# First stage by two groups of feature tiles, both gate row sets in one stationary tile, pooling sums and v split moved, decay columns in one product

**Profile.** How to read it: one execution, slowest core, us unless ns; L and a number is a source line. 1 busy time by engine, 2 the same in 40 slices (tenths; PEclk the granted TensorE clock), 3 DMA queues, 4 the chain that set the end, 5 groups by cost and what they waited for, 6 DMA issues and landing times.

```text
span 1044.9 us, 13749 instructions
## 1 busy us (share of the span) xinstructions
PE 977.4 (94%) x4761; PEld 772.7 (74%) x4761; DVE 692.1 (66%) x948; ACT 443.9 (42%) x623; POOL 167.8 (16%) x212
## 2 busy tenths in 40 slices
PE   8799998999999999989999997899999999999983
PEld 5599996567777767856667876688888888888741
DVE  6679579124535455526458998876899954899638
ACT  2432221142534344222032022566888853688432
POOL 2323271401000000100003431111110101020030
PEclk9999988999999999999999998899999999999997
DMA  9986455420303020722335134995999978699583
GB/s 337 374 305 205 138 168 165 162 81 19 83 1 121 1 81 1 272 101 66 136 117 205 41 138 142 333 392 178 403 398 398 400 277 313 227 399 398 207 284 135
DMA packets 85253, 214.27 MB, mean 205 GB/s; under 512 B 7070, under 2 KB 7348, under 8 KB 85212
## 3 DMA queue, kind: packets, MB, share of 16 engines
q1 hardware_dynamic: 66000, 149.45, 39.0%
q0 software_dynamic: 14928, 49.56, 14.0%
q10 hardware_dynamic: 4284, 14.71, 3.7%
HBM read 190.58 MB, written 23.11 MB: 204 GB/s over the span
## 4 chain that ended last, share of the span: by engine, by line
PE 79%; DVE 9%; DMA 4%; ACT 3%; POOL 2%; SPq 2%; issue 1%; ACTq 0%; DVEq 0%; POOLq 0%
PE ps L1993 28%; PE ps L1747 25%; PE ps L1617 6%; PE ps L1733 6%; PE ps L1865 2%; DMA ring<-in_w_mod 1%; PE ps L1987 1%; SPq L539 1%; PE ps L1805 1%; PE ps L1718 1%; PE ps L1970 1%; ACT w_hi L844 1%; PE ps L1859 1%; PE ps L1854 1%; DMA R_h<-in_w_mod 1%
## 5 line engine op out<-in xcount | busy, mean ns | idle before, releaser
L1747 PE MATMUL ps<-w_hi,uT_hi 128*128 128x512 f32 x320 | 132.9, 415 | 10.8 <-DVE w_lo L1164 6.4
L1747 PE MATMUL ps<-w_lo,uT_hi 128*128 128x512 f32 x320 | 126.6, 396 | 0.0
L1164 DVE TENSOR_TENSOR w_lo<-ring,w_hi 128x1024 fp32r<-128x1024 f32 x52 | 61.8, 1221 | 44.4 <-ACT w_hi L844 43.4
L1747 PEld LDWEIGHTS ps<-w_hi,uT_hi 128*128 128x128 f32 x320 | 60.8, 190 | 27.8 <-issue 10.4
L1428 DVE TENSOR_TENSOR wa_lo<-ring,wa_hi 128x1024 fp32r<-128x1024 f32 x64 | 74.1, 1219 | 0.5
L1747 PEld LDWEIGHTS ps<-w_lo,uT_hi 128*128 128x128 f32 x320 | 60.6, 190 | 13.5
L909 ACT ACTIVATE R_x<-ps 128x512 f32<-128x512 f32 x30 | 17.9, 596 | 115.9 <-PE ps L1747 115.9
L844 ACT CAST w_hi<-ring 128x1024 fp32r<-128x1024 f32 x52 | 53.1, 1054 | 27.0 <-PE ps L1747 15.6
L1747 PE MATMUL ps<-w_hi,uT_lo_a 128*128 128x512 f32 x160 | 64.0, 400 | 0.0
L961 ACT CAST wa_hi<-ring 128x1024 fp32r<-128x1024 f32 x64 | 62.4, 1047 | 0.0
L1747 PE MATMUL ps<-w_hi,uT_lo_b 128*128 128x512 f32 x160 | 62.3, 389 | 0.0
(11 more groups left out here) (435 smaller groups left out, 2305.5 us busy)
## 6 DMA issues: line engine op xcount, KB each, us to landing
ring<-in_w_up SPq DMA_DIRECT2D x64, 512.0 KB, 8.8
ring<-in_w_in SPq DMA_DIRECT2D x11, 2048.0 KB, 9.0
R_d<-in_w_up SPq DMA_DIRECT2D x32, 512.0 KB, 10.8
R_p<-in_w_down SPq DMA_DIRECT2D x32, 512.0 KB, 9.4
R_h<-in_w_down SPq DMA_DIRECT2D x32, 512.0 KB, 10.0
y_slots<-R_m ACTq DMA_DIRECT2D x19, 512.0 KB, 6.2
ring<-in_w_mod SPq DMA_DIRECT2D x8, 1024.0 KB, 15.3
R_h<-in_w_mod POOLq DMA_DIRECT2D x16, 512.0 KB, 4.3
```

Of the source, the lines that this page charges most:

```text
L1164: tt(lo[:, at], weights(name)[:, at], hi[:, at].bitcast(F32), ALU.subtract).then_inc(S["w_split"], 1)
L1747: i = mm(out, parts(k)[a][:, tok(j)], w[b][:, k], start=(k == 0 and a + b == 0), stop=(k == KD - 1 and b == 1))
```

**Starting point.**

| what | value |
|---|---|
| median of 3 runs | 1052.96 us (1052.73 to 1056.37) |
| profiled execution | 1046.95 us |
| span of its profile | 1044.9 us |
| TensorE matmul busy | 977.4 us (94%) |
| VectorE busy | 692.1 us (66%) |
| ScalarE busy | 443.9 us (42%) |
| GpSimd busy | 167.8 us (16%) |
| mean granted TensorE clock | 0.972 |

**Computes.**

```python
# x: 128 context tokens and 512 latent tokens, D_MODEL = 1024, float32
x = LN(x)                                    # latents: plus a position embedding first
mod = silu(cond) @ w_mod + b_mod             # shift1, scale1, gate1, shift2, scale2, gate2; one row per condition
u = x * (1 + scale1) + shift1
z = u @ w_in                                 # q, k, v, o | i/f gates (16 columns) | fourier, pooling | 3 merge gates
# A: bidirectional chunked mLSTM: lf = log_sigmoid(f), running-max stabiliser, decays between chunks, then norm, sigmoid(o)
# B: Re(2-D DFT) of the 256 fourier channels
# C: pooled = mean over 2/4/8/16 positions of the 256 pooling channels, minus the token; per-group matrix
out = (ga * (A @ w_pa) + gb * (B @ w_pb) + gc * (C @ w_pc)) @ w_out
x = LN1(alpha * x + gate1 * out)
u2 = x * (1 + scale2) + shift2
x = LN2(alpha * x + gate2 * HierMoE(u2))     # 16 experts, top group, then top 2 in it
```

**Change tried.** The modulation chunks come in the order scale, shift of features 0 to 511, then scale, shift of features 512 to 1023, and transposes, affine, split and gate products go by these two groups; the context tiles no longer come last for both groups. The columns of both gate row sets stand in one stationary tile of 100 columns (the second set at 64) instead of two of 36. Of the padded pooling tiles only the borders are cleared, instead of the whole region. On GpSimd the sums of the pooling windows come after the loads of all 24 modulation pieces, their scaling and the subtraction after the stores of the folded rows. The split of v's weights comes after 14 pieces instead of 16. The decays are multiplied into a block by the selector on VectorE, and one product of a column of ones spreads them instead of eight.

```diff
@@ -115,13 +116,10 @@
     for c in range(4):
         fill(("mod", c), f"b{c % 2}")
         fill(("modcol", c), "b3")
-    for d in range(KD):
-        fill(("xT", d), ("p4", "p5", "p6", "p7")[d % 4])
-    for k in range(2):
-        fill(("xTc", k), ("p4", "p5")[k])
-    for r in range(2):
-        fill(("zg", r, 1), ("b0", "b1")[r])
-        fill(("zg", r, 0), ("b2", "b3")[r])
+    for n, (kind, i) in enumerate(X_ORDER):
+        fill((kind, i), ("p4", "p5", "p6")[n % 3])
+    fill(("zg", 1), "b2")
+    fill(("zg", 0), "p7")
     for m, part in enumerate(("fp", "k", "q")):
         for c in range(4):
             pair = ("b0", "b1") if c % 2 == 0 else ("b2", "b3")
...
@@ -179,6 +177,12 @@
 
 
 
+X_ORDER = [(kind, i) for k in range(2) for kind, i in [("xT", 4 * k + a) for a in range(4)] + [("xTc", k)]]
+
+
+def x_count(kind, i):
+
+    return X_ORDER.index((kind, i)) + 1
 UNITS = [(0, 0), (0, 1)] + [(j, d) for i in range(4) for d, j in ((0, 1 + i), (1, 4 - i))]
 FIRST_VISIT = [not any(UNITS[v][0] == UNITS[u][0] for v in range(u)) for u in range(len(UNITS))]
 
...
@@ -205,7 +209,7 @@
     def krows(w):
         return w[0].rearrange("(k p) n -> p k n", p=P)
 
-    mod_chunks = [ktiles(w_mod0, BW * i, BW) for i in (2, 3, 0, 1)]
+    mod_chunks = [ktiles(w_mod0, BW * i, BW) for i in (2, 0, 3, 1)]
     chunks = []
     mixer = [("fp", ktiles(w_in0, COL_FP, 512), ("fp", 3, 0)), ("k", ktiles(w_in0, COL_K, 512), ("k", 3, 0)),
              ("q", ktiles(w_in0, COL_Q, 512), ("q", 3, 0)), ("v", ktiles(w_in0, COL_V, 512), ("v", NT - 1)),
...
@@ -303,9 +307,9 @@
                                                           k_weighted[:, :, :].rearrange("p h t -> p (h t)")]
         u_lat = R_p[:, 0:3 * T_LAT].rearrange("p (b t) -> p b t", b=3)
         u_ctx = R_p[:, 3 * T_LAT:3 * T_LAT + KD * T_CTX].rearrange("p (k t) -> p k t", k=KD)
-        w_gates = R_h[:, 0:KD * 2 * ROWS].rearrange("p (k n) -> p k n", k=KD)
-        wg_hi = rounded("wg_hi", "R_h", 1400, KD * 2 * ROWS)
-        wg_lo = rounded("wg_lo", "R_h", 1400 + KD * 2 * ROWS, KD * 2 * ROWS)
+        w_gates = R_h[:, 0:KD * ROWS2].rearrange("p (k n) -> p k n", k=KD)
+        wg_hi = rounded("wg_hi", "R_h", KD * ROWS2, KD * ROWS2)
+        wg_lo = rounded("wg_lo", "R_h", 2 * KD * ROWS2, KD * ROWS2)
         zfT = R_m[:, 0:2 * T].rearrange("p (c t) -> p c t", c=2)
         pad0 = 2 * T
         zp_pad, sum_a, sum_b = (R_m[:, pad0 + i * 2 * PADW:pad0 + (i + 1) * 2 * PADW].rearrange("p (c t) -> p c t", c=2)
...
@@ -598,7 +603,7 @@
 
             cleared = Counted(pool, "cleared")
             cleared(nc.gpsimd.memset(cond[:], 0.0), wait=False)
-            cleared(nc.gpsimd.memset(R_h[:, 0:KD * 2 * ROWS], 0.0), wait=False)
+            cleared(nc.gpsimd.memset(R_h[:, 0:KD * ROWS2], 0.0), wait=False)
             cleared(nc.gpsimd.memset(w_pool_sb, 0.0), wait=False)
             cleared(nc.gpsimd.memset(gate_bias[0:ROWS, :], 0.0), wait=False)
             cleared(nc.gpsimd.memset(decays[:], 0.0), wait=False)
...
@@ -616,7 +621,7 @@
                 pool.wait_ge(S["wg_loaded"], 16)
                 for d in range(NDIR):
                     for s in range(2):
-                        at = s * ROWS + 32 * d
+                        at = 64 * s + 32 * d
                         nc.gpsimd.tensor_copy(w_gates[:, :, at:at + H], wg_raw[:, :, (2 * d + s) * H:(2 * d + s + 1) * H]
                                               ).then_inc(S["gates_placed"], 1)
                 take(pool, ("mod", 3))
...
@@ -641,11 +646,11 @@
                            decays[:].rearrange("p (a h) d -> p a (h d)", a=1).to_broadcast([P, 2 * (MAXT - NE), H * P])
                            ).then_inc(S["zeros_stored"], 16)
             pool.wait_ge(S["xn_ready"], NT)
-            zp_clear = nc.gpsimd.memset(R_m[:, pad0:pad0 + 6 * PADW], 0.0)
-            chain(zp_clear)
+            for c0, c1 in ((0, 8), (8 + T_CTX, 24 + T_CTX), (PADW - 8, PADW)):
+                chain(nc.gpsimd.memset(zp_pad[:, :, c0:c1], 0.0), wait=False)
+            chain(nc.gpsimd.memset(sum_a[:, :, 0:1], 0.0))
             for s in (1, 0):
-                take(pool, ("zg", 0, s))
-                take(pool, ("zg", 1, s))
+                take(pool, ("zg", s))
             load_mod_pieces(0, 3)
 
             def load_mod_bias(v):
...
@@ -664,30 +669,21 @@
                                    ).then_inc(S["mod_stored"], 16)
             load_mod_bias(0)
             load_mod_bias(2)
-            load_mod_pieces(3, 8)
+            load_mod_pieces(3, 11)
+            store_mod_row(0)
+            load_mod_pieces(11, 13)
+            pool.wait_ge(S["mod_stored"], 64)
+            load_mod_bias(1)
+            load_mod_pieces(13, 24)
             for c_ in (2, 3):
                 for s in (1, 0):
                     was_read(pool, ("fp", c_, s))
             nc_t = nc.gpsimd.tensor_tensor
             W = PADW
             chain(nc_t(sum_a[:, :, 1:W], zp_pad[:, :, 0:W - 1], zp_pad[:, :, 1:W], ALU.add))
-            load_mod_pieces(8, 10)
             chain(nc_t(sum_b[:, :, 2:W - 1], sum_a[:, :, 1:W - 2], sum_a[:, :, 3:W], ALU.add))
-            load_mod_pieces(10, 11)
             chain(nc_t(sum_a[:, 1, 4:W - 3], sum_b[:, 1, 2:W - 5], sum_b[:, 1, 6:W - 1], ALU.add))
-            load_mod_pieces(11, 12)
             chain(nc_t(sum_b[64:P, 1, 8:W - 7], sum_a[64:P, 1, 4:W - 11], sum_a[64:P, 1, 12:W - 3], ALU.add))
-            store_mod_row(0)
-            load_mod_pieces(12, 13)
-            pool.wait_ge(S["inv_loaded"], 16)
-            for s, (t0, n, c0) in enumerate(SEG):
-                chain(nc_t(sum_a[0:64, :, c0:c0 + n], sum_a[0:64, :, c0:c0 + n], inv_cnt[0:64, :, t0:t0 + n], ALU.mult))
-                chain(nc_t(sum_a[64:P, :, c0:c0 + n], sum_b[64:P, :, c0:c0 + n], inv_cnt[64:P, :, t0:t0 + n], ALU.mult))
-                load_mod_pieces(13 + s, 14 + s)
-            nc_t(sum_a[:, :, :], sum_a[:, :, :], zp_pad[:, :, :], ALU.subtract).then_inc(S["pooled_ready"], 1)
-            pool.wait_ge(S["mod_stored"], 64)
-            load_mod_bias(1)
-            load_mod_pieces(15, 24)
             take(pool, ("rowsum", 1))
             for g in range(4):
                 at = (g % 2) * BW
...
@@ -704,6 +700,11 @@
                 at = (g % 2) * BW
                 pool.dma_start(mod_rows[g // 2:g // 2 + 1, 4 * D + at:4 * D + at + BW], fold_mul[32 * g:32 * g + 1, :]).then_inc(S["mod_stored"], 16)
                 pool.dma_start(mod_rows[g // 2:g // 2 + 1, 3 * D + at:3 * D + at + BW], fold_add[32 * g:32 * g + 1, :]).then_inc(S["mod_stored"], 16)
+            pool.wait_ge(S["inv_loaded"], 16)
+            for t0, n, c0 in SEG:
+                chain(nc_t(sum_a[0:64, :, c0:c0 + n], sum_a[0:64, :, c0:c0 + n], inv_cnt[0:64, :, t0:t0 + n], ALU.mult))
+                chain(nc_t(sum_a[64:P, :, c0:c0 + n], sum_b[64:P, :, c0:c0 + n], inv_cnt[64:P, :, t0:t0 + n], ALU.mult))
+            nc_t(sum_a[:, :, :], sum_a[:, :, :], zp_pad[:, :, :], ALU.subtract).then_inc(S["pooled_ready"], 1)
             was_read(pool, ("U", 1))
             with nc.allow_non_contiguous_dma(reason="normaliser columns"):
                 for d in range(NDIR):
...
@@ -809,26 +810,31 @@
             for j in range(NT):
                 nc.scalar.activation(xn_tok[:, j], x_tok[:, j], ACT.Identity, bias=shift_mean[:, j:j + 1],
                                      scale=rstd[:, j:j + 1]).then_inc(S["xn_ready"], 1)
-            evict_mod(2)
-
-            for d in range(KD):
-                if d == 4:
-                    evict_mod(3)
-                if d % 4 == 0:
-                    was_read(act, ("modcol", 2 + d // 4))
+            def affine_latents(d):
+
                 take(act, ("xT", d))
                 if d >= 3:
-                    act.wait_ge(S["uT_ready"], d - 2)
+                    act.wait_ge(S["uT_ready"], x_count("xT", d - 3))
                 release(nc.scalar.activation(u_lat[:, d % 3], bank(gbank(("xT", d)))[:, 0:T_LAT], ACT.Identity,
                                              bias=affine1[:, 1, d, 1:2], scale=affine1[:, 0, d, 1:2]), ("xT", d))
 
-            for k in range(2):
+            def affine_context(k):
+
                 name = ("xTc", k)
                 take(act, name)
                 for d in range(4 * k, 4 * k + 4):
-                    i = nc.scalar.activation(u_ctx[:, d], bank(4 + k)[:, (d % 4) * P:(d % 4) * P + P], ACT.Identity,
+                    i = nc.scalar.activation(u_ctx[:, d], bank(gbank(name))[:, (d % 4) * P:(d % 4) * P + P], ACT.Identity,
                                              bias=affine1[:, 1, d, 0:1], scale=affine1[:, 0, d, 0:1])
                 release(i, name)
+            for k in range(2):
+                was_read(act, ("modcol", 2 * k + 1))
+                for d in range(4 * k, 4 * k + 4):
+                    affine_latents(d)
+                if k == 0:
+                    evict_mod(2)
+                affine_context(k)
+                if k == 0:
+                    evict_mod(3)
 
```

(125 more changed lines are left out.)

**Forecast.** TensorE was taken to set the time from the second half of the modulation weights on, except where it waits. Gains of 18 us, perhaps 1 to 2 from the clock, less 3, gave about 17: 1036 us, from 1029 to 1045.

**After the run.** Change in run time: -1.4%.

| | before | after |
|---|---|---|
| median of the timed executions | 1052.85 us (1049.53 to 1056.37, 4) | 1038.26 us (1035.16 to 1040.61, 4) |
| ratio, 95% interval | | 0.9859 [0.9818, 0.9900] |
| the profiled execution, its span | 1046.95, 1044.9 us | 1038.30, 1035.9 us |
| first product of the fourier and pooling projection | 60.0 us | 50.0 us |
| last q product starts | 145.4 us | 137.0 us |

The kernel became 14.6 us faster by the medians. The trace has 16.0 us of gain where the scan starts. Behind that point both programs are the same, and yet the two profiled executions differ there by 7.0 us the other way. The profiled execution of before, at 1046.95 us, is faster than every other execution of that kernel in this study (1049.53 to 1056.81), so the two spans, 9.0 us apart, understate the gain; the medians are the measure, and the marks in the table tell where it comes from.

The account below looks back on a forecast made before the run.

Parts of the forecast that it names:

- three gains: On TensorE: about 9.5 us at the gates, 3.2 us at the decay columns, 5.50 us at the split of v; together 18 us.
- The two main gains: The gates, about 9.5 us before the first projection, and the split of v, 5.50 us of TensorE waiting.
- the gates: Before the first projection: 48 of 96 gate products remain and a held VectorE cast shortens; start near 50, about 9.5 us gained.
- the decay columns: Ahead of v: 16 products of 3.55 us become one of about 0.3, so 3.2 us gained.
- the clock: In the gap ahead of v: TensorE's clock falls less, perhaps 1 to 2 us gained.
- Part of the cast's delay was to stay: Before the first projection: part of the delay from the VectorE cast held for 6.59 us remains; no size given.
- The last modulation chunk was to arrive as before: In the gate stage: the last chunk still arrives when it did, with the first projection expected to start near 50.
- The gain at the gates was to be kept through the projections: Behind the gates: TensorE is nearly always busy, so the about 9.5 us was counted fully towards the end.
- The split of v: Before the v products: split two pieces earlier, loads no longer behind pooling operations, so TensorE's 5.50 us wait goes.
- The deduction of 3 us: GpSimd's moved pooling work slows VectorE beside the last modulation pieces and comes closer to the pooling product: 3 us taken off.
- The whole gain was to reach the end: Behind the touched places: TensorE is nearly always busy, so about 17 us should reach the end of the kernel.

**Why the prediction was right, and which of its steps were not.**

The forecast was 1036 us, 17 less, by three gains, a little from the clock and a deduction; measured were 1038.26 us and 14.6 less. The two main gains came about by the waits and products that were named. The main cause of the outcome lies in two places of the first 160 us: TensorE does half as many gate products and no longer waits 4.5 us for a VectorE cast that a GpSimd memset held, so that the projection behind them starts at 50.0 us and not at 60.0; and it no longer waits 5.5 us for the split of v's weights behind a late load, so that, with 1.7 us from the shorter column products, v starts at 146.2 and not at 161.9. That the sum came near was in part luck: the gates, the decay columns and the clock gave about 3.5 us less than was put down for them, and the 3 us taken off for the moved pooling work were not lost.

- The gates: expected were about 9.5 us, from 48 products fewer and a VectorE cast that GpSimd's memset had held for 6.59 us. Measured were 10.0 us at the start of the projection. With the memset of the whole region put back alone, a cast took 6.06 us and the projection started at 55.2 us. With the two gate sets apart again it started at 59.8, about 2.5 us of it a bank wait that this experiment added and 1.3 us a lower clock behind that wait. With the kernel before and these two changes alone it started at 52.0, 1.5 us of it a lower clock, and the last q product at 137.3, against 137.0 in the changed kernel. The two groups of feature tiles, to which the forecast gave no price of their own, gave 0.3 us there, between two single traces. The Trainium skill, "SBUF — State Buffer", section "Who interferes with whom", says that a VectorE copy or cast can enter a mode that takes the port pair it shares with GpSimd, and that the engine that comes second is blocked for the whole instruction. By that rule a memset of GpSimd can hold a cast; the traces agree, with 6.06 us for a cast with the memset and 0.42 to 0.68 without.
- Two statements inside that step failed, in opposite directions. Part of the cast's delay was to stay: nothing stayed. The last modulation chunk was to arrive as before and so set the pace: it was multiplied at 38.41 and not at 35.26, without a wait for its load, behind work queued ahead of it on TensorE.
- The gain at the gates was to be kept through the projections. Of 10.0 us, 8.4 were left at the end of q: the first projection now starts before its own weights are split and waits 1.4 us for VectorE.
- The decay columns, 16 small products that spread the decays and became one: expected were 3.2 us. The decay products fell from 3.55 to 0.62 us, but the 40 column products ahead of them rose from 5.92 to 7.21 us, at a granted clock of 0.61 in place of 0.76, so that from the first of the 40 to the end of the decays it is 1.7 us less (147.02 to 156.34 before, 138.61 to 146.22 after). In six further kernels the same 40 products took 5.34 to 8.00 us, so that most of what is missing, 1.3 us, is not shown to be an effect of the change; the rest is that the one product took 0.6 us and not 0.3. With the late load and the later split put back, the shorter columns only lengthened the wait behind them to 7.08 us.
- The split of v: TensorE's wait of 5.50 us for the split of v's weights went, as forecast. The forecast named both moves, the earlier split and the loads that no longer stand behind pooling work. Either alone does it: with the split alone moved, v started at 146.1 us, with the loads alone at 146.3, with neither at 154.1.
- The clock was to give 1 to 2 us, by falling less in the gap ahead of v. This step had the place wrong: in the kernel before the clock already stood at its lower level, 0.50, in the 3.6 us ahead of the gap, and without the gap it fell all the same, within the 40 column products. It came back 4.0 us into the v products in place of 5.0, and the v products take 0.5 us less (33.4 to 33.0).
- The deduction of 3 us for GpSimd's pooling work, moved behind the loads, was the step that was mis-sized most. The collision with VectorE is real, 10.24 us for four multiply-adds that take 4.87 undisturbed, but VectorE's last multiply-add ended 1.4 us before TensorE began the last sum of rows, and the pooled sums were ready 7.3 us before their product. It cost nothing.
- The whole gain was to reach the end: of 16.0 us at the start of the scan 14.6 are in the medians. The difference lies within the spread. Behind the scan the same instructions took 825.0 to 832.8 us in the eight profiled executions, with the lowest in the one of before. In one stretch near the end, for one, the granted clock was 1.00 over 20.4 us in the profile of before and 0.85 over 23.3 us in the one after.

What stays open: what the moved loads and the earlier split of v are worth at the end. The traces have 7.6 us of it at the scan, the medians 3.9 with overlapping intervals. And the joined gate sets were not measured free of the added wait; some 6 us at the start of the projection is an estimate.

**What to carry to other kernels.**

Look for the memset or copy of the idle engine beside a held cast: a clear of 4032 columns that TensorE never waited for itself cost it 5.2 us, and clearing the borders, 0.48 us, was enough. Where two engines hand a buffer ring around, the load that is issued behind other work is the one to look for, and either the issue or the consumer's order can be moved; doing both bought slack here and no time. A product that is narrow in its stationary tile can be joined with its neighbour: 36 and 100 columns took the same 0.147 us.

**What the runs showed of the hardware.**

- A product with 320 moving columns took 0.147 us from one to the next with stationary tiles of 36, 100 and 128 columns alike. The Trainium skill, "TensorE: Matmul & The Clock Gate", section "Back-to-back issue gap", has the gap of an isolated product as a function of the moving columns alone; an estimate by it is 0.136 us at full clock, and the runs show 0.147.
- The held cast lasts longer than the memset's record, 6.59 and 6.06 us against 3.60, and begins 2.7 and 2.2 us before it; both times it ends 0.28 us behind it. The Trainium skill, "Perfetto Trace Analysis", section "GPSIMD Engine Instruction", holds that a GpSimd span in a profile is not to be relied on. The differing starts beside the equal ends would fit that, and which of the two engines truly began first is not shown here.
- A VectorE multiply-add with two inputs in SBUF took 3.42 us beside GpSimd's multiplications and 1.28 without; four took 10.24 us beside its additions and 4.87 without.
- The granted clock fell to its lower level while TensorE was recorded as busy with 40 products of 8 moving columns on 36 rows: they took 0.148 us each in the kernel before and 0.180 after the change, with a mean clock of 0.76 and 0.61 over them, and 0.134 to 0.200 in six further kernels.
